# Other order and other waits for the loads of the setup, and two of three weight pairs asked for one stage later

**Profile.** How to read it: one execution, slowest core, us unless ns; L and a number is a source line. 1 busy time by engine, 2 the same in 40 slices (tenths; PEclk the granted TensorE clock), 3 DMA queues, 4 the chain that set the end, 5 groups by cost and what they waited for, 6 DMA issues and landing times. The chain is left out here.

```text
span 2914.3 us, 44421 instructions
## 1 busy us (share of the span) xinstructions
PE 2664.1 (91%) x18106; PEld 2048.6 (70%) x18107; DVE 1382.3 (47%) x1896; ACT 907.1 (31%) x1042; POOL 7.5 (0%) x12
## 2 busy tenths in 40 slices
PE   6999899999989969859999999999999789887998
PEld 6999789989979958644444444444444388776998
DVE  5645556466456646544244222221222448254893
ACT  4325334354325412511111212121122262123662
POOL 0000000000000000000000000000000000000000
PEclk9999899999999979859999999999999899898998
DMA  6664545646365640169979999999989633332452
GB/s 212 217 240 132 217 131 188 246 157 243 132 232 164 218 153 1 59 216 411 419 316 414 419 419 419 420 420 421 420 347 385 220 97 121 126 149 87 131 201 72
DMA packets 258013, 698.92 MB, mean 240 GB/s; under 512 B 18529, under 2 KB 176812, under 8 KB 208588
## 3 DMA queue, kind: packets, MB, share of 16 engines
q1 hardware_dynamic: 257570, 697.17, 63.0%
q10 hardware_dynamic: 330, 0.10, 0.0%
HBM read 696.18 MB, written 1.05 MB: 239 GB/s over the span
## 5 line engine op out<-in xcount | busy, mean ns | idle before, releaser
L749 PE MATMUL bank<-h_high,weight_parts 128*128 128x256 f32 x4352 | 783.3, 282 | 15.3 <-DVE weight_parts L737 14.9
L749 PEld LDWEIGHTS bank<-h_high,weight_parts 128*128 128x128 f32 x4352 | 674.8, 190 | 19.0 <-issue 15.4
L737 DVE TENSOR_TENSOR weight_parts<-weight_slots,weight_parts 128x2048 fp32r<-128x2048 f32 x208 | 473.3, 2288 | 248.6 <-ACT weight_parts L731 248.1
L2693 PE MATMUL bank<-weight_slots,item_x 128*64 128x512 f32 x2176 | 497.6, 605 | 23.8 <-DMA weight_slots<-in_w_mlp 23.8
L731 ACT ACTIVATE weight_parts<-weight_slots 128x2048 fp32r<-128x2048 f32 x208 | 394.4, 1911 | 382.6 <-DMA weight_slots<-in_ffn_w_in 111.7
L749 PE MATMUL bank<-h_part,weight_parts 128*128 128x256 f32 x1680 | 473.7, 282 | 0.0
L2693 PEld LDWEIGHTS bank<-weight_slots,item_x 128*64 128x64 f32 x2176 | 152.4, 138 | 316.2 <-issue 288.1
L2868 DVE TENSOR_TENSOR expert_sum_then_keys<-bank,expert_sum_then_keys 128x512 f32<-128x512 f32 x136 | 84.5, 684 | 496.7 <-PE bank L2737 496.7
L749 PEld LDWEIGHTS bank<-h_part,weight_parts 128*128 128x128 f32 x1680 | 316.3, 188 | 0.1
L749 PE MATMUL bank<-hidden_high,weight_parts 128*128 (+1 forms) x1760 | 305.2, 278 | 5.3 <-DVE weight_parts L737 5.3
L749 PEld LDWEIGHTS bank<-hidden_high,weight_parts 128*128 128x128 f32 x1760 | 268.6, 189 | 5.6 <-issue 5.6
(11 more groups left out here) (544 smaller groups left out, 2775.5 us busy)
## 6 DMA issues: line engine op xcount, KB each, us to landing
weight_slots<-in_w_mlp SPq DMA_DIRECT2D x384, 1024.0 KB, 17.2
weight_slots<-in_ffn_w_in SPq DMA_DIRECT2D x88, 1024.0 KB, 5.1
weight_slots<-in_ffn_w_out SPq DMA_DIRECT2D x44, 1024.0 KB, 7.2
weight_slots<-in_ffn_w_up SPq DMA_DIRECT2D x22, 1024.0 KB, 5.1
weight_slots<-in_a_w_in SPq DMA_DIRECT2D x16, 1024.0 KB, 6.6
weight_slots<-in_w_in SPq DMA_DIRECT2D x16, 1024.0 KB, 5.7
weight_slots<-in_ffn_w_down SPq DMA_DIRECT2D x11, 1024.0 KB, 7.3
weight_slots<-in_a_w_out SPq DMA_DIRECT2D x8, 1024.0 KB, 15.7
```

The lines of the kernel that those rows point to most:

```text
L737: K.nc.vector.tensor_tensor(low, place, high.bitcast(F32), ALU.subtract)\
L749: m = K.nc.tensor.matmul(out, stationary[a], moving[b], start=start and n == 0, stop=stop and n == 2, **flags)
L2693: m = nc.tensor.matmul(ps[c // 2][half(c % 2), :], x[:, s, :], ring.slot(s)[:, c * 512:(c + 1) * 512], start=s == 0, stop=s == 7, skip_gro ...
```

**Old kernel.**

- time, median of 3 runs (lowest to highest): 2921.75 us (2918.09 to 2923.12)
- the profiled execution: time, span: 2916.09 us, 2914.3 us
- TensorE busy: 2664.1 us (91%)
- VectorE busy: 1382.3 us (47%)
- ScalarE busy: 907.1 us (31%)
- mean granted TensorE clock: 0.95 of full speed
- DMA: 698.92 MB, mean 240 GB/s

**Task.**

```python
def swiglu(h, w_in, w_out):
    gate, up = jnp.split(h @ w_in, 2, axis=-1)
    return (jax.nn.silu(gate) * up) @ w_out

def first_block(x, ffn_norm, ffn_w_in, ffn_w_out, mix_norm, ...):
    for i in range(DEPTH):
        x = x + 0.5 * swiglu(rmsnorm(x, ffn_norm[i, 0]), ffn_w_in[i, 0], ffn_w_out[i, 0])
        ...
    return rmsnorm(x, final_norm)

def reference(x, ffn_norm, ffn_w_in, ...):
    x = first_block(x, ...)
    x = second_block(x, ...)
    return third_block(x, ...)
```

**Patch.** The setup asks for the identity and x first, and for the rest of the constants behind the parameter rows, on ScalarE's queue and with a semaphore of its own. TensorE waits for the identity before its transposes, and for the rest of the constants at the end of its part. The rows no longer wait for earlier rows of their chain; the wait for all of them ahead of the transposes stays. Of the three pairs of weight units of the first feed-forward, one is issued in the setup, and two by the first lines of the feed-forward's own SyncE part, ahead of the first slice of the modulation weights.

```diff
@@ class PairWeights
-        self.ring, self.view, self.issued = K.ring, w_in.rearrange("(t p) n -> p t n", p=P), False
+        self.ring, self.view, self.issued = K.ring, w_in.rearrange("(t p) n -> p t n", p=P), 0
...
-    def issue(self, sp):
-        if self.issued:
-            return
-        self.issued = True
-        for pair, units in enumerate(self.units):
-            for g, unit in enumerate(units):
+    def issue(self, sp, pairs=3):
+        for pair in range(self.issued, pairs):
+            for g, unit in enumerate(self.units[pair]):
                 self.ring.vacant(sp, unit)
                 self.load(sp, unit, pair * 256 + g * FF)
+        self.issued = max(self.issued, pairs)
@@ def setup
             for n_piece, (g, p, n, src) in enumerate(pieces):
-                k, chain = divmod(n_piece, CHAINS)
+                chain = n_piece % CHAINS
                 if chain % 2 == half:
-                    if k:
-                        eng.wait_ge(rows_in[chain], 16 * k)
                     eng.dma_start(raw[p:p + n, g, :], src).then_inc(rows_in[chain], 16)
 
         @block.sync
         def _(sp):
-            sp.dma_start(K.consts[:, :], const).then_inc(consts_in, 16)
+            sp.dma_start(K.consts[:, 0:P], const[:, 0:P]).then_inc(ident_in, 16)
             sp.dma_start(tokens[:, :, :], a["x"][0].rearrange("(b p) d -> p b d", p=P)).then_inc(x_in, 16)
             load_rows(sp, 0)
-            first.issue(sp)
+            first.issue(sp, 1)
...
         @block.scalar
         def _(act):
             load_rows(act, 1)
+            act.dma_start(K.consts[:, P:], const[:, P:]).then_inc(consts_in, 16)
...
         @block.tensor
         def _(pe):
-            pe.wait_ge(consts_in, 16)
+            pe.wait_ge(ident_in, 16)
             pe.wait_ge(x_in, 16)
...
                 if g % 4 == 3 or g == groups - 1:
                     m.then_inc(banks.full[at[0]], 1)
+            pe.wait_ge(consts_in, 16)
```

More of the change, by code:

```diff
@@ L1281, in setup @@
     x_banks = [banks.take(4 + j) for j in range(4)]
-    consts_in, x_in, zeroed = (nc.alloc_semaphore(n) for n in ("consts_in", "x_in", "rows_zeroed"))
+    consts_in, ident_in, x_in, zeroed = (nc.alloc_semaphore(n) for n in ("consts_in", "ident_in", "x_in", "rows_zeroed"))
     CHAINS = 12
```

**Estimate beforehand.** The last engine to finish the setup was taken to set the first matmul, with one TensorE chain behind it; 10 us off the start, 0 to 2 back, net 9: 2921.75 - 9 = 2912.75, forecast 2912.8 us, range 2908 to 2919.

**Effect.** Run time stayed within half a per cent, down by 0.18%.

| | before | after |
|---|---|---|
| time, median of 20 runs each (lowest to highest) | 2917.32 us (2911.61 to 2923.34) | 2910.39 us (2904.48 to 2921.60) |
| ratio of after to before, 95% interval | | 0.9982 (0.9974 to 0.9990) |
| span of the profiled execution | 2914.3 us | 2908.3 us |
| start of the first feed-forward (ScalarE's first square) | 25.81 us | 19.76 us |

The kernel is 0.18% faster, which is 5.3 us of 2917.32, with an interval of 2.9 to 7.6 us; the two medians lie 6.9 us apart, inside that interval. The three runs before the change, on which the prediction stood, lay high: 20 runs give 2917.32 us for the same kernel instead of 2921.75.

The account below looks back on a forecast made before the run.

Parts of the forecast that it names:

- What ended the setup: Barrier before the first feed-forward: SyncE, issuing six weight units until 25.4 us, comes last; with one pair it would not.
- What the issuing costs: SyncE in the setup: one pair needs a third of 12.74 us, 4.2 us, so issuing ends near 12.2.
- The rows without waves: Parameter rows in the setup: without waits for earlier rows, all asked for by 8 us; copy ends near 13.
- The new last wait: End of setup: the rest of the constants, sharing queues with the pair, come last, between 13 and 17 us.
- The sum: First feed-forward starts 10 us earlier, 0 to 2 us may come back as a wait: net 9 us.
- the four units that are now asked for late: First feed-forward: issued in its first 8.5 us, third needed after 9.2, so 0 to 2 us may return.
- the end of the setup: Start of the first feed-forward: near 16 us instead of 25.85, 10 us less.
- The absolute time: Whole kernel: 2921.75 - 9, forecast as 2912.8 us.
- the band of 0.2% either way: Whole kernel: time within 0.2% of the kernel before, chance 0.16.

**Why the prediction was right in kind and too large in size.**

**What ended the setup: right, and the main cause.** The prediction said that SyncE, which issued six weight units of 1 MB until 25.4 us, was the last to reach the meeting of the engines between the setup and the first feed-forward, and that with two units it would not be. That is the cause of the gain. With the split of the pairs alone the first feed-forward started at 18.64 us instead of 25.81 and the kernel took 0.9983 of its time (0.9973 to 0.9993), all that the whole change gives (0.9982, 0.9974 to 0.9990). With the new order of the loads alone and all six units still in the setup it started at 26.33 and took 0.9999 (0.9986 to 1.0011).

**What the issuing costs: wrong as a fixed price, without harm.** The prediction priced an issue at 12.74 / 6 = 2.1 us, so 4.2 us for a pair, and put the end of the pair's issue at about 12.2. In the kernel after, the pair took SyncE 6.1 us (7.37 to 13.42); with the old order of the loads and only the pairs split it took 1.6 us (12.47 to 14.02). Both ends lay more than 4 us ahead of the meeting, so the error cost nothing. The price belongs to the traffic. When the six were issued from 7.54 us on, with constants and rows still to be moved, they took 18.36 us and ended at 25.9; issued from 12.66 on, they took 12.74 and ended at 25.4. In both cases the last three took 2.8 to 3.4 us each while units landed 3.0 us apart, and the first unit had wholly landed at 19.74 and 19.19 us: asked for earlier, the units landed no earlier, and the issuing ended no earlier. That the issuing keeps step with the landings is read from these times; no run tested it by itself.

**The rows without waves: this step failed.** The prediction said that without the waits for earlier rows all rows would be asked for by 8 us, which held (the last issue is at 6.79; it counted about 17 issues on each queue, and there are 15), and that the copy of the parameters, which ends the work on the rows, would end near 13. It ended at 19.46, later than the 18.70 of the kernel before. Asking was not what the last row waited for. The transposes of the rows, ahead of that copy, started at 17.64 us; with the constants held back they started at 14.05, with the rows cut into multiples of 16 at 15.10, with the weight pair held back at 17.03, and with all three at 12.98. So the constants, moved behind the rows on the other queue, took back what the missing waits gave: in the kernel that kept the old order and the waves and only split the pairs, the same transposes started at 16.53, 1.1 us earlier, though its last row was asked for at 11.89.

Constants and uneven rows met on one DMA engine. The last row's 16 parts had landed by 11.97 us but for one, which came at 17.23, 0.2 us behind the single landing of a piece of 89 rows. From 12.95 to 15.38 us seven of the last rows, of 512 bytes, each started just ahead of a packet of 9,872 bytes of the constants, one every 0.41 us; when the constants had ended, 22 rows started within 0.5 us. With the constants held back the last row packet started 3.5 us earlier, at 12.79 instead of 16.29.

The Trainium skill, DMA: Bandwidth & Descriptors, section "Queues, rings and completion order", says that each DMA engine takes turns between its queue rows packet by packet; the trace agrees, with one row packet to one packet of the constants over those seven. The same page, section "Why a DMA increments its semaphore by 16 and not by 1", says that a transfer issued from SyncE or ScalarE is spread over the largest number of engines up to 16 that divides its outer count; by this rule a piece of 89 rows runs on one engine, and a piece of 80 on 16. The trace agrees, with one landing for the 89 rows, and so does the run with the cut pieces, in which the transposes started 2.5 us earlier.

**The new last wait: wrong.** The prediction said that the rest of the constants would be the last to come, between 13 and 17 us. They were asked for at 6.68 and landed 9.8 us later, at 16.5, inside that, but the rows came after them, at 17.2.

**The sum.** The prediction took 25.85 - 16 = 10 us off the start of the first feed-forward and gave 0 to 2 back for the four units that are now asked for late: 9 us. The trace shows 6.1 us off (19.76 for 25.81). Nothing came back. ScalarE reached the late units 10.0 us into the feed-forward instead of 9.3, but TensorE never waited for one of them: it was busy in all of the 30 us from 30 to 60, in both kernels, and from the start of the feed-forward to the first matmul on split weights it took 10.38 us (19.76 to 30.14), with 10.41 before (25.81 to 36.22). The mis-sized term is the end of the setup, put at 16 us and measured at 19.76. The 6.1 us then stay to the end: the last feed-forward's loop starts 6.0 us earlier, 2699.1 for 2705.1, and the runs give 5.3 us (2.9 to 7.6).

**The absolute time.** The predicted 2912.8 us lies 2.4 us above the measured 2910.39. That nearness is partly luck: it counted from 2921.75, 4.4 us above the 2917.32 that 20 runs of the kernel before gave, and the saving of 9 us was too large by 2.1 beside the 6.9 between the medians, so that one error made up for half of the other. By the ratio 5.3 us were gained of 9 forecast. The measured 0.18% lies just inside the band of 0.2% either way, which had a chance of 0.16; faster by more than that had 0.80.

**What to carry to other kernels.**

At a meeting of all engines look for the one that comes last, and count the engine that only issues transfers: here its last issues took 2.8 to 3.4 us each, as long as the data took to land, and moving loads that nobody reads yet behind the barrier freed all the others. Once that tail is gone, the next wait is worth a look before its price is put into a sum: asking earlier helps only what waits for the asking, and small pieces that everybody needs should not share the engines with a large load that is needed later (3.6 us here). Loads of a few dozen short rows are best cut so that their number spreads evenly (2.5 us here). And where a load is late, count its landings: 15 parts in time and one 5 us late is one engine's trouble, and not the bandwidth's.

**What had not been expected.**

- With the waits between rows removed and the constants moved behind them, the rows came later: the last one was asked for at 6.79 instead of 12.01 us, and the transposes started at 17.64 instead of 16.89.
- The same six issues took 12.74 us or 18.36 us, depending on what lay ahead of them in the queues, and ended at 25.4 or 25.9 either way.
- One profile is not a measure of such a change. The kernel with the split alone had a span of 2902.7 us, 11.6 less than the kernel before, of which the earlier start of the first feed-forward explains 7.2; the kernel with the order alone had 2922.0, 7.7 more, of which it explains 0.5. Yet their ratios over 10 and more runs are 0.9983 and 0.9999. The 20 runs each of the kernels before and after are spread over 12 and 17 us, more than twice the effect; the place of the first feed-forward's start in the trace and the median of many runs agree, a single span does not. What makes the spread was not looked into.
